# All high products of a unit ahead of its low products, with the wait for the low half between them

## The edit

In `cols_half` the sixteen products with high weights are put first, behind a wait for the high half of the chunk alone. Then comes the wait for the low half, and then the sixteen products with low weights. The products, their shapes, their banks and the release at the end are those of before.

```diff
                 hi, lo = tiles(wh, c), tiles(wl, c)
                 both = AHL[:, :, :].rearrange("p (a k) n -> p k a n", a=2)
+                e.wait_ge(*at("act_wh", c))
+                for k in range(8):
+                    for f in range(2):
+                        fs = slice(f * P, (f + 1) * P)
+                        e.matmul(psD[pair][:, f, :], hi[:, k, fs], both[:, k, :, :], start=k == 0, stop=False, skip_group_check=True)
                 e.wait_ge(*at("dve_wl", c))
                 for k in range(8):
                     for f in range(2):
-                        o = psD[pair][:, f, :]
+                        o = psD[pair][:, f, S:2 * S]
                         fs = slice(f * P, (f + 1) * P)
-                        e.matmul(o, hi[:, k, fs], both[:, k, :, :], start=k == 0, stop=False, skip_group_check=True)
                         if k == 7 and f == 1:
-                            e.matmul(o[:, S:2 * S], lo[:, k, fs], AH[:, k, :], start=False, stop=True, skip_group_check=True).then_inc(*up("pe_used", c))
+                            e.matmul(o, lo[:, k, fs], AH[:, k, :], start=False, stop=True, skip_group_check=True).then_inc(*up("pe_used", c))
                         else:
-                            e.matmul(o[:, S:2 * S], lo[:, k, fs], AH[:, k, :], start=False, stop=k == 7, skip_group_check=True)
+                            e.matmul(o, lo[:, k, fs], AH[:, k, :], start=False, stop=k == 7, skip_group_check=True)
```

## What the kernel has to compute

```python
def squared_relu_mlp(x, w1, w2):
    return jnp.square(jax.nn.relu(x @ w1)) @ w2

    for i in range(DEPTH_2):
        ...
        x = x + rms_norm(h, norm_g[i, 1])
        h = squared_relu_mlp(rms_norm(x, norm_g[i, 2]), mlp_w1[i], mlp_w2[i])
        x = x + rms_norm(h, norm_g[i, 3])
```

## Baseline

| what | before |
|---|---|
| median of 3 runs | 1992.46 us |
| profiled execution, its own time | 1993.23 us |
| span in the profile | 1991.4 us |
| TensorE busy with products | 1971.4 us (99%) |
| TensorE, weight loads | 1670.7 us (84%) |
| VectorE busy | 1342.5 us (67%) |
| ScalarE busy | 965.2 us (48%) |
| mean granted TensorE clock | 0.999 |

### Profiler output for the unedited kernel

The page is one execution under the profiler, slowest core; times in us unless marked ns, Lnnn a source line. Parts: engine busy times, 40 slices in busy tenths (PEclk is TensorE's granted clock), DMA queues, the critical chain, the costliest instruction groups (busy, mean ns, idle before and its releaser), DMA issues.

```text
span 1991.4 us, 26383 instructions
## 1 busy us (share of the span) xinstructions
PE 1971.4 (99%) x11046; PEld 1670.7 (84%) x11046; DVE 1342.5 (67%) x1496; ACT 965.2 (48%) x1148; POOL 46.3 (2%) x89
## 2 busy tenths in 40 slices
PE   8999999999999999999999999999999999999998
PEld 6889888888988887788888688888888888778887
DVE  5876666687566775676568865566865667667565
ACT  6655444755544543354445554454544444345443
POOL 0000000000000000000000000000000000000000
PEclk9999999999999999999999999999999999999999
DMA  7425654523665555545657355547565555455653
GB/s 243 141 83 173 198 188 164 171 96 123 220 198 186 189 170 190 169 148 192 207 193 210 124 198 187 189 152 230 193 202 187 173 193 188 157 173 172 197 189 106
DMA packets 239558, 351.68 MB, mean 177 GB/s; under 512 B 15952, under 2 KB 134096, under 8 KB 239440
## 3 DMA queue, kind: packets, MB, share of 16 engines
q1 hardware_dynamic: 238864, 349.27, 53.8%
q10 hardware_dynamic: 576, 0.73, 0.1%
HBM read 344.83 MB, written 1.05 MB: 174 GB/s over the span
## 4 chain that ended last, share of the span: by engine, by line
PE 95%; DVE 1%; ACT 1%; DMA 1%; issue 0%; SPq 0%; DVEq 0%; ACTq 0%
PE psD L2199 20%; PE psD L2212 15%; PE psD L2213 15%; PE psD L2217 13%; PE psD L2203 9%; PE psD L2181 3%; PE psD L2180 3%; PE psD L2185 3%; PE psD L2215 2%; PE psD L2531 1%; DMA raw<-in_w_in 1%; PE psD L2479 1%; PE psD L2603 1%; PE psD L2604 1%; PE psD L2844 1%; PE psD L2296 1%
## 5 line engine op out<-in xcount | busy, mean ns | idle before, releaser
L1211 DVE TENSOR_TENSOR wl<-raw,wh 128x2048 fp32r<-128x2048 f32 (+2 forms) x327 | 723.5, 2219 | 258.1 <-ACT wh L675 257.4
L675 ACT ACTIVATE wh<-raw 128x2048 fp32r<-128x2048 f32 (+2 forms) x327 | 605.2, 1854 | 306.3 <-PE psD L2215 243.0
L2199 PE MATMUL psD<-AHL,wh 128*128 128x512 f32 x1664 | 589.2, 398 | 0.0
L2203 PE MATMUL psD<-AHL,wl 128*128 128x256 f32 x1560 | 438.1, 281 | 0.0
L2199 PEld LDWEIGHTS psD<-AHL,wh 128*128 128x128 f32 x1664 | 312.7, 188 | 77.5
L2212 PE MATMUL psD<-wh,HH 128*128 128x512 f32 x864 | 339.5, 393 | 0.1
L2213 PE MATMUL psD<-wl,HH 128*128 128x512 f32 x864 | 336.5, 389 | 0.0
L2203 PEld LDWEIGHTS psD<-AHL,wl 128*128 128x128 f32 x1560 | 294.6, 189 | 1.2
L2217 PE MATMUL psD<-wh,HL 128*128 128x512 f32 x735 | 286.6, 390 | 0.0
L2212 PE MATMUL psD<-wh,AHL 128*128 128x512 f32 (+3 forms) x516 | 199.3, 386 | 2.5 <-DVE AHL L1247 1.7
L2213 PE MATMUL psD<-wl,AHL 128*128 128x512 f32 (+3 forms) x516 | 192.8, 374 | 0.0
(11 more groups left out here) (403 smaller groups left out, 2252.0 us busy)
## 6 DMA issues: line engine op xcount, KB each, us to landing
raw<-in_mlp_w SPq DMA_DIRECT2D x128, 1024.0 KB, 5.4
raw<-in_ret_w_in SPq DMA_DIRECT2D x48, 1024.0 KB, 5.1
raw<-in_w_gate SPq DMA_DIRECT2D x20, 1024.0 KB, 5.3
raw<-in_w_up SPq DMA_DIRECT2D x20, 1024.0 KB, 5.3
raw<-in_w_down SPq DMA_DIRECT2D x20, 1024.0 KB, 5.2
raw<-in_ret_w_out SPq DMA_DIRECT2D x16, 1024.0 KB, 5.1
raw<-in_w_in SPq DMA_DIRECT2D x15, 1024.0 KB, 5.3
raw<-in_cf_w_pw SPq DMA_DIRECT2D x12, 1024.0 KB, 6.4
```

The costliest lines, as they stand in the source:

```text
L675: e.activation(wh[q % NHL][:, 0:kt * n], raw[q % NRAW][:, 0:kt * n], ACT.Copy).then_inc(*up("act_wh", q))
L1211: e.tensor_tensor(wl[q % NHL][:, 0:kt * n], raw[q % NRAW][:, 0:kt * n], wh[q % NHL][:, 0:kt * n].bitcast(F32), ALU.subtract).then_inc(*up( ...
L2199: e.matmul(o, hi[:, k, fs], both[:, k, :, :], start=k == 0, stop=False, skip_group_check=True)
L2203: e.matmul(o[:, S:2 * S], lo[:, k, fs], AH[:, k, :], start=False, stop=k == 7, skip_group_check=True)
```

## Forecast, written ahead of the run

TensorE, busy with products for 1971.4 of 1991.4 us, was taken as the bound. Sorted units of 5.61 us in place of 5.65 us save about 0.047 us each, 4.9 us over 104 units: 1987.6 us, range 1980.5 to 1995 us.

## On the chip

Run time stayed within half a per cent, down by 0.48%.

The changed kernel took 1982.73 us, the median of five runs (1982.35 to 1983.99), against 1992.46 us before; the ratio is 0.9952 with a 95% interval of 0.9940 to 0.9964. The forecast was 1987.6 us with a range of 1980.5 to 1995 us. The time lies in the range and on the side that was thought likeliest, but the gain is 9.7 us where 4.9 us had been worked out.

The account below looks back on a forecast made before the run.

Parts of the forecast that it names:

- TensorE as the bound: Whole kernel: TensorE bounds it, its products being busy for 1971.4 of 1991.4 us.
- the wait worth nothing: Low-half wait in `cols_half`: relaxing it gains next to nothing; TensorE waited for a low half only once, 0.8 us.
- The ceiling of 11 us: Pairs in `cols_half`: settled 0.3467 us, 0.0067 us less than now, saves at most 11 us over 1,664 pairs.
- The price that stays: Head of each sorted run in `cols_half`: settling adds 0.06 us a unit, making 5.61 us in place of 5.65 us.
- The price of alternating two lengths: Old order in `cols_half`: the extra over settled products comes from alternating lengths and fades over a run's first products.
- The rival: `cols_half` high products: two-block 512 columns cost 0.233 us, pair stays 0.353 us, kernel 1992.5 us; chance of within 0.2%: 0.40.
- The way to the slower side: `cols_half`: high products keep 0.24 us, low ones lose their gain; pair 0.36 us, kernel 2003 us; chance of over 0.2% slower: 0.13.

Follow-up runs that it names:

- own banks: Kernel before, `cols_half` as two high products, fourteen high-low pairs, two low; each pair's low product writes the same bank as its high one: 1985.39 us, ratio 0.9962.
- crossed ones: Kernel before, `cols_half` as two high products, fourteen high-low pairs, two low; each low product writes the other bank than the high one ahead: 1985.72 us, ratio 0.9965.

## Review

### Why the prediction was right in its direction and half as large as the gain

**The main cause.** The kernel became 9.7 us faster because TensorE takes 512-column and 256-column products, each with its own weight load, at a slower pace in the strict turns of the old order than when products of one length stand together. A unit of 32 products took 5.65 us in turns and takes 5.57 us sorted; over 104 units, from start to start, that is 587.6 us against 578.1 us. TensorE is busy for 99% of the span and its products follow each other without a gap, so all of it reaches the end. With every product made 512 columns long, in the old order, a pair took 0.4533 us, exactly twice the settled 0.2267 us, and the kernel 2158.94 us. So the cost hangs on the mixed lengths, not on the change between high and low weight tiles or on writing one bank twice running. Nor does the changed kernel point to the form of the activation operand: behind products of `rows_part`, whose 512 columns lie in one block, those that take their 512 columns from two blocks lost nothing (sixteen in 3.63 us).

**TensorE as the bound, and the wait worth nothing: right.** Before, TensorE waited only 0.8 us for a low half, in a form of product that was not touched. With the new order and the old wait the kernel took 1983.21 us, the same as the changed one within its interval, and its units 578.2 us together. The wait is no part of the gain.

**The ceiling of 11 us: right.** The prediction took the settled distances from start to start, each length in a long run of its own, 0.2267 us and 0.120 us, made a pair of 0.3467 us of them, and held it against the 0.3533 us of before. A unit of the changed kernel takes 5.566 us, 0.348 us for a high and a low product.

**The price that stays: mis-sized, and this is the step that failed.** The prediction charged each sorted unit 0.06 us for settling. It took that from the first twelve row products (those of `rows_part`, all of 512 columns) behind a unit of before (2.78 us in place of 2.72 us), and so left 4.9 us of the 11. But those twelve stood behind an alternating unit, and that costs more: behind a sorted unit the same twelve take 2.74 us. The high run of a sorted unit takes 3.65 us, 0.03 us above sixteen settled products, and 3.63 us, nothing above, where it stands behind row products. The low run, for which the sum had the settled pace, gets 0.01 us of it back, as its first two products follow each other after 0.113 and 0.119 us in place of 0.120. The whole unit is 0.019 us above the settled 5.547 us and not 0.06. Put into the same sum, 104 x (5.650 - 5.566) gives 8.7 us in place of 4.9; the quicker heads of the groups of units (5.64 us before, 5.54 us after) and the row products behind the groups (0.9 us) bring the rest.

**"The price of alternating two lengths": right for this kernel, too simple as a rule.** Two variants that share one row of lengths, fourteen pairs in turn between two high and two low products, took 1985.72 us and 1985.39 us with different banks. In both, 54 units took 5.56 us and 50 took over 5.6 us, with the same instructions: in 56 units with own banks and 55 with crossed ones a settled pair took 0.3467 us, in the rest 0.3533 us. By this pace a unit behind row products was slow 32 times of 32, and one directly behind a slow unit was quick 48 times of 48 with own banks and 48 of 49 with crossed ones. Strict turns are therefore not slow in themselves; they are slow when they are entered in a certain state, and in the old order all 104 units were slow. The price isn't one per change of length either: runs of 2, 4, 8 and 16 high products gave units of 5.573, 5.613, 5.586 and 5.566 us, so that runs of four were dearer than runs of two. What that state is inside TensorE is open: no run here shows it.

**The rival, that a product whose 512 columns come from two blocks costs 0.233 us by itself: wrong.** Sixteen of them took 3.63 us in the changed kernel, 0.227 us each. **The way to the slower side**, high products at 0.24 us and low ones at 0.12 us, did not come about: the longest distance in a unit of the changed kernel is 0.236 us, at the head of the high run, and from the sixth product on it is 0.227 us.

The Trainium skill, "TensorE: Matmul & The Clock Gate", section "Back-to-back issue gap", says that in a stream of weight loads and products the spacing is set by both, and gives N / 2.4 + 2.5 ns as the gap of an isolated product, 216 ns at 512 columns. For this stream the formula is too low at both lengths: the measured 226.7 and 120 ns are 13.3 ns above 512 / 2.4 and 256 / 2.4. The section's sustained 131 ns at 512 columns does not hold for these fp32r products; here the measured 226.7 ns decide.

### What to carry to other kernels

On an engine with no gaps, an order of instructions has a pace, and it is read from the distances between starts: take the settled distance of each kind where it stands alone, and their sum is the pace to aim for where kinds are mixed. When mixed lengths run above that sum, put products of one length together; here runs of two or of sixteen brought nearly all of it, while runs of four brought less than half, so the size of the run is to be tried and not reasoned. A settling cost read behind the pattern that is to be removed belongs in part to that pattern (0.06 us behind alternating units, 0.03 us behind sorted ones), and is not carried over whole to the new one.

### What the runs showed of the hardware that was not expected

- TensorE takes the same row of products at two paces, 0.3467 and 0.3533 us a pair, in neighbouring units of one run, and it does so the same way in two kernels with the same row of lengths and different banks (50 units of over 5.6 us and 54 of 5.56 us in each). The pace is handed on from unit to unit: nearly every unit directly behind a slow one is quick.
- The cost of grouping isn't monotone: 103, 26, 66, 39 and 19 ns a unit for runs of 1, 2, 4, 8 and 16.
- A settled product takes its columns at 2.4 GHz and 13.3 ns on top, whether it has 256 or 512 columns (120 and 226.7 ns). This isn't a rule for shorter ones: products of 128 columns stand 109 ns apart in the kernel before.
- The length of a weight load's row in the profile doesn't bound the pace. The kernel before, timeline (start us, length us):

```profile
1072.08 0.19 PEld L2180 LDWEIGHTS psD<-AHL,wh 128*128 128x128 f32 x1
1072.20 0.28 PE L2180 MATMUL psD<-AHL,wh 128*128 128x256 f32 x1
1072.20 0.19 PEld L2181 LDWEIGHTS psD<-AHL,wh 128*128 128x128 f32 x1
1072.32 0.28 PE L2181 MATMUL psD<-AHL,wh 128*128 128x256 f32 x1
```

  The rows of the loads are 188 ns long and start 120 ns apart, each with the product ahead of its own. The Trainium skill, "TensorE: Matmul & The Clock Gate", section "Step-by-step: what each phase is for", says that the next tile's weights load while this tile's product runs; the traces agree, since the load for the product at 1072.32 us begins with the product at 1072.20 us.
